# Own jobs' high and low row groups: combined by two evictions and an add, then transposed, in place of a combining matmul

### What is the reference?

```python
xn = rmsnorm(x, g_mix)
(mq, mk, mv, mo, mi, mf, aq, ak, av, iq, ik, iw, cq, gt) = split_in(xn @ w_in)
# three branches: mLSTM (mq mk mv mo mi mf), sparse attention (aq ak av iq ik iw), memory attention (cq, mem_k, mem_v)
proj = jnp.einsum('btnc,ncd->btnd', branches, w_branch)
gates = jax.nn.sigmoid(gt.reshape(B, T, N_BRANCH, D_MODEL))
merged = jnp.sum(gates * proj, axis=2)
h = x + merged @ w_out
u = rmsnorm(h, g_ffn) @ w_up          # then a causal conv of width 3, silu(gate) * value
y = h + (silu(gate) * val) @ w_down   # then a final RMSNorm
```

### What was edited?

It concerns 33 of the 63 own jobs: all but `out`, `up` and `down`. Their stationary gets 20 columns of zeros between the two groups, so that the low group's rows begin at partition 64 of the bank (108 rows in place of 88). ScalarE evicts the two groups with two instructions, the low one into the 512 columns that the context jobs also use for their sample rows; VectorE adds the two in SBUF a unit later; the turn is then four plain transposes of 44x128. GpSimd rotates 44 rows in place of 88, and the turn of `aq` and `iq` comes a unit later. The room for the wider tiles is taken from the ring of weight slots, which has 9 in place of 10. Cut from the diff are the norm's factors and sums for the new rows, semaphores, waits for the zeros, and tables no longer used.

```diff
+LO = 64
+HL = LO + R
+SUMMED = ("cq", "mq", "mo", "g", "aq", "iq", "br0", "br1", "br2")
...
-NR, NH = 15-5, 5
+NR, NH = 9, 5
...
     for j in JOBS:
+        if j.name in SUMMED:
+            put(j.last + 1, ("add_rows", j))
+    for j in JOBS:
         if j.kind == "own":
-            late = 3 if j.name in ("aq", "iq") else 2 if j.name[0:2]=="br" else 2 if j.name=="out" else 2 if j.name=="up" else 2 if j.name=="down" and j.i<3 else 2
+            late = 4 if j.name in ("aq", "iq") else 2 if j.name[0:2]=="br" else 2 if j.name=="out" else 2 if j.name=="up" else 2 if j.name=="down" and j.i<3 else 2
...
         r = Region(REST, END)
-        xo, xst = r("x_own", [KT, R]), r("x_own_parts", [KT, H2], F32R)
+        xo, xst = r("x_own", [KT, R]), r("x_own_parts", [KT, HL], F32R)
...
         at = r.off
-        bst = [r(f"branch_parts{b}", [8, H2], F32R) for b in range(3)]
+        bst = [r(f"branch_parts{b}", [8, HL], F32R) for b in range(3)]
...
-        ROWS = [H2 if j.name != "down" else 2 * RF for j in OWN]
+        ROWS = [HL if j.name in SUMMED else H2 if j.name != "down" else 2 * RF for j in OWN]
+
+        def rows_read(eng, j):
+
+            before = max((i for i in JOBS if (i.name in SUMMED or i.kind == "ctx") and i.last < j.last), key=lambda i: i.last, default=None)
+            if before is not None:
+                eng.wait_ge(s.ctx_out if before.kind == "ctx" else s.added, before.n + 1)
         INPUT = {"br0": 0, "br1": 1, "br2": 2}
...
-                m = 2 * RF if j.name == "down" else H2
+                m = ROWS[j.n]
                 out = G[j.banks[0]][0:m, :]
...
             def turn(j):
 
-                pe.wait_ge(s.evicted, j.n + 1)
+                pe.wait_ge(s.added if j.name in SUMMED else s.evicted, j.n + 1)
                 if j.name in ("aq", "iq"):
                     pe.wait_ge(s.roped, 1 + [("iq", 0), ("aq", 0), ("aq", 1)].index((j.name, j.i)))
                 if j.n:
...
+                if j.name in SUMMED:
+                    for f in range(4):
+                        last = turn_(TB[:, f * R:f * R + R], gs[0:R, j.n % 2, f * P:f * P + P])
+                    last.then_inc(s.turned, 1)
+                    return
                 for f in range(4):
                     last = mm(TB[:, f * w:f * w + w], gs[0:m, j.n % 2, f * P:f * P + P], both)
                 last.then_inc(s.turned, 1)
...
                     m = ROWS[j.n]
+                    if j.name in SUMMED:
+                        if j.n >= 2:
+                            act.wait_ge(s.turned, j.n - 1)
+                        hi, lo = gs[0:R, j.n % 2, :], lo_rows[0:R, :]
+                        if j.name in INPUT:
+                            act.copy(hi, G[j.banks[0]][0:R, :])
+                            rows_read(act, j)
+                            ins = act.copy(lo, G[j.banks[0]][LO:HL, :])
+                        else:
+                            act.wait_ge(s.inv, 1)
+                            act.activation(hi, G[j.banks[0]][0:R, :], ACT.Identity, scale=v1[0:R, 2, :])
+                            rows_read(act, j)
+                            ins = act.activation(lo, G[j.banks[0]][LO:HL, :], ACT.Identity, scale=v1[LO:HL, 2, :])
+                        ins.then_inc(s.evicted, 1)
+                        return
                     if j.n >= 2:
                         act.wait_ge(s.turned, j.n - 1)
                     out, in_ = gs[0:m, j.n % 2, :], G[j.banks[0]][0:m, :]
-                    if j.name in ("out", "down") or j.name in INPUT:
+                    if j.name in ("out", "down"):
                         ins = act.copy(out, in_)
                     else:
-                        v = v2 if j.name == "up" else v1
-                        act.wait_ge(s.inv, 5 if j.name == "up" else 1)
-                        ins = act.activation(out, in_, ACT.Identity, scale=v[0:m, 2, :])
+                        act.wait_ge(s.inv, 5)
+                        ins = act.activation(out, in_, ACT.Identity, scale=v2[0:m, 2, :])
                     ins.then_inc(s.evicted, 1)
                     return
...
-                    act.wait_ge(s.ctx_out, j.n)
+                    rows_read(act, j)
...
+                lo_part(xst[:, :, LO:HL], xg[:, :, :], xst[:, :, 0:R], s.x_st)
+                own_.settle()
+                dve.tensor_copy(sqd[:, R:LO], sqd[:, 0:LO - R])
+                dve.tensor_copy(sqd[:, LO:HL], sqd[:, 0:R]).then_inc(s.own_squares, 1)
...
+            def add_rows(j):
+                dve.wait_ge(s.evicted, j.n + 1)
+                rows = gs[0:R, j.n % 2, :]
+                dve.tensor_tensor(rows, rows, lo_rows[0:R, :], ALU.add).then_inc(s.added, 1)
...
-                lo_part(bst[2][:, 2 * h:2 * h + 2, R:H2], heads(M[2][:, 0:H2], 2), bst[2][:, 2 * h:2 * h + 2, 0:R], s.c_lo)
+                lo_part(bst[2][:, 2 * h:2 * h + 2, LO:HL], heads(M[2][:, 0:H2], 2), bst[2][:, 2 * h:2 * h + 2, 0:R], s.c_lo)
...
-                pool.wait_ge(s.evicted, j.n + 1)
-                x = heads(gs[0:H2, j.n % 2, :], h)[:, :, 0:d // 4].rearrange("p h (e w) -> p h e w", e=2)
-                rotate(x, ropeo[0:H2, 0, at:at + w], ropeo[0:H2, 1, at:at + w], turned_part(H2, h, d, rot[0:H2, :]))
+                pool.wait_ge(s.added, j.n + 1)
+                x = heads(gs[0:R, j.n % 2, :], h)[:, :, 0:d // 4].rearrange("p h (e w) -> p h e w", e=2)
+                rotate(x, ropeo[0:R, 0, at:at + w], ropeo[0:R, 1, at:at + w], turned_part(R, h, d, rot[0:R, :]))
                 pool.sem_inc(s.roped, 1)
...
+                for b in range(2):
+                    pool.memset(f32(bst[b][:, :, R:LO]), 0.0).then_inc(s.gaps, 1)
...
+            pool.memset(f32(xst[:, :, R:LO]), 0.0).then_inc(s.gaps, 1)
+            pool.memset(f32(bst[2][:, :, R:LO]), 0.0).then_inc(s.gaps, 1)
...
```

More of the change, by code:

```diff
@@ L292, in __init__ @@
             sem("c_valued"), sem("c_hi"), sem("c_lo"), sem("if_turned"), sem("gates"), sem("rows"))
-        self.ikeyT, self.ikey_lo, self.ikey, self.keysT, self.keys, self.iw_psum = (
-            sem("ikeyT"), sem("ikey_lo"), sem("ikey"), sem("keysT"), sem("keys"), sem("iw_psum"))
+        self.ikeyT, self.added, self.ikey, self.keysT, self.keys, self.iw_psum = (
+            sem("ikeyT"), sem("added"), sem("ikey"), sem("keysT"), sem("keys"), sem("iw_psum"))
         self.iw, self.logits, self.logits_new, self.relu, self.score, self.squares_read = (
             sem("iw"), sem("logits"), sem("logits_new"), sem("relu"), sem("score"), sem("squares_read"))
-        self.selected, self.k_roped, self.i_roped, self.q_scored, self.q_max, self.q_exp = (
-            sem("selected"), sem("k_roped"), sem("i_roped"), sem("q_scored"), sem("q_max"), sem("q_exp"))
+        self.gaps, self.k_roped, self.i_roped, self.q_scored, self.q_max, self.q_exp = (
+            sem("gaps"), sem("k_roped"), sem("i_roped"), sem("q_scored"), sem("q_max"), sem("q_exp"))
         self.q_prob, self.q_turned, self.q_pT, self.q_valued, self.q_hi, self.q_lo = (
@@ L425, in layer @@
         acc, part = r("merged", [KT, R]), r("merged_part", [4, R])
-        gcols, consts = r("norm_gains", [4, KT]), r("consts", [2 * P + R + H2])
+        gcols, consts = r("norm_gains", [4, KT]), r("consts", [2 * P + R])
         ident, ones = consts[:, 0:P], consts[:, P:2 * P]
-        II, II2 = consts[0:H2, 2 * P:2 * P + R], consts[0:H2, 2 * P + R:2 * P + R + H2]
+        II = consts[0:H2, 2 * P:2 * P + R]
         II42 = r("combine_ffn", [RF])
@@ L432, in layer @@
         flags = r("flags", [2])
-        sqd = r("own_square_sum", [H2])
+        sqd = r("own_square_sum", [HL])
         v1, vm_, vx = r("own_rms", [3, 1]), r("mem_rms", [3, 2]), r("x_rms", [4, 3])
@@ L545, in begin @@
                     pe.wait_ge(s.x_st, 1)
+                    pe.wait_ge(s.gaps, 2)
+                if j.name == "br1" and j.i == 0:
+                    pe.wait_ge(s.gaps, 4)
                 if j.name == "br0" and j.i == 0:
@@ L608, in sums @@
                     pe.wait_ge(s.own_squares, 1)
-                    last = mm(M[0][0:H2, 0:1], sqd[:, :], one)
+                    last = mm(M[0][0:HL, 0:1], sqd[:, :], one)
                 elif i == 1:
@@ L622, in sums @@
                     pe.wait_ge(s.h_square, 1)
-                    last = mm(M[0][0:H2, 0:1], sqd[:, :], one)
+                    last = mm(M[0][0:H2, 0:1], sqd[:, 0:H2], one)
                 last.then_inc(s.summed, 1)
@@ L875, in rms @@
             def rms(i):
-                v, n = ((v1, H2), (vm_, P), (vr, P), (vx, P), (v2, H2), (vf, P))[i]
+                v, n = ((v1, HL), (vm_, P), (vr, P), (vx, P), (v2, H2), (vf, P))[i]
                 act.wait_ge(s.var, i + 1)
@@ L1098, in own_parts @@
                 dve.wait_ge(s.x_hi, 1)
-                lo_part(xst[:, :, R:H2], xg[:, :, :], xst[:, :, 0:R], s.x_st)
+                lo_part(xst[:, :, LO:HL], xg[:, :, :], xst[:, :, 0:R], s.x_st)
                 own_.settle()
-                dve.tensor_copy(sqd[:, R:H2], sqd[:, 0:R]).then_inc(s.own_squares, 1)
```

(15 more changed lines are left out.)

### What did one profiled run look like?

One profiled execution on the slowest core, in us unless ns is written; L12 is line 12 of the kernel. 1 busy time (PEld: TensorE's weight loads), 2 busy tenths in 40 slices (PEclk: granted clock), 3 DMA queues, 4 the chain that ended last, 5 costly groups with the idle time before them and its releaser, 6 DMA issues.

```text
span 1082.9 us, 12713 instructions; the slowest of 8 cores (1072.2 to 1082.9 us)
## 1 busy us (share of the span) xinstructions
PE 942.6 (87%) x4385; PEld 658.7 (61%) x4385; DVE 864.6 (80%) x1109; ACT 740.6 (68%) x976; POOL 47.9 (4%) x79
## 2 busy tenths in 40 slices
PE   5799999999998999999999998878777877777786
PEld 5697767877766776777785575444444444434343
DVE  4968877666997777767749999989888888987786
ACT  5546656676656775567647787888787887866674
POOL 0200011250000000200000000000000000000000
PEclk9899997999998999999989998898998999999998
DMA  9989887996996889479999999999999999999994
GB/s 277 311 256 332 240 248 231 282 307 206 288 298 228 280 296 313 146 264 316 328 330 338 314 343 323 341 330 330 323 339 330 326 334 334 332 334 332 332 335 140
DMA packets 88999, 321.74 MB, mean 297 GB/s; under 512 B 10407, under 2 KB 10611, under 8 KB 88424
## 3 DMA queue, kind: packets, MB, share of 16 engines
q1 hardware_dynamic: 86488, 312.69, 88.6%
q0 software_dynamic: 2448, 8.25, 2.4%
HBM read 316.48 MB, written 4.42 MB: 296 GB/s over the span
## 4 chain that ended last, share of the span: by engine, by line
PE 46%; DMA 25%; DVE 20%; ACT 5%; issue 3%; SPq 1%; ACTq 0%; DVEq 0%
PE bank L530 45%; DVE w_lo L1079 9%; DMA w_raw_late<-in_w 9%; DMA w_raw<-in_w 8%; DMA w_raw_more<-in_w 8%; ACT w_hi L845 3%; DVE w_lo_more L1079 2%; DVE w_lo_late L1079 1%; PE bank L533 1%; ACT conv L950 1%; DVE score L1326 1%; DVE conv L1237 1%; DVE top L1324 1%; DVE conv L1231 1%; SPq L497 0%
## 5 line engine op out<-in xcount | busy, mean ns | idle before, releaser
L1079 DVE TENSOR_TENSOR w_lo<-w_raw,w_hi 128x1024 fp32r<-128x1024 f32 (+1 forms) x449 | 532.9, 1220 | 122.8 <-ACT w_hi L845 119.6
L845 ACT CAST w_hi<-w_raw 128x1024 fp32r<-128x1024 f32 (+1 forms) x449 | 455.5, 1042 | 158.9 <-PE bank L530 83.2
L530 PE MATMUL bank<-w_hi,h_parts 128*88 128x512 f32 x352 | 157.3, 447 | 57.2 <-DVE w_lo L1079 28.9
L530 PE MATMUL bank<-w_hi,x_own_parts 128*88 128x512 f32 x336 | 137.1, 408 | 3.0 <-DVE w_lo L1079 3.0
L530 PE MATMUL bank<-w_lo,x_own_parts 128*88 128x512 f32 x336 | 134.0, 399 | 0.0
L530 PEld LDWEIGHTS bank<-w_hi,h_parts 128*88 128x88 f32 x352 | 59.6, 169 | 118.6 <-DVE w_lo L1079 45.8
L1079 DVE TENSOR_TENSOR w_lo_more<-w_raw_more,w_hi 128x1024 fp32r<-128x1024 f32 x83 | 99.1, 1221 | 16.0 <-ACT w_hi L845 15.6
L530 PE MATMUL bank<-w_hi,y_parts 128*84 128x512 f32 x176 | 75.2, 427 | 27.8 <-DVE w_lo L1079 16.8
L845 ACT CAST w_hi<-w_raw_more 128x1024 fp32r<-128x1024 f32 x83 | 85.0, 1047 | 18.0 <-DMA w_raw_more<-in_w 15.9
L530 PE MATMUL bank<-w_lo,h_parts 128*88 128x512 f32 x188 | 81.4, 433 | 0.0
L530 PE MATMUL bank<-w_hi,x_hi 128*128 128x512 f32 (+2 forms) x192 | 74.2, 386 | 3.8 <-DVE w_lo L1079 3.7
(11 more groups left out here) (333 smaller groups left out, 1488.7 us busy)
## 6 DMA issues: line engine op xcount, KB each, us to landing
w_raw<-in_w SPq DMA_DIRECT2D x441, 512.0 KB, 8.9
w_raw_more<-in_w SPq DMA_DIRECT2D x83, 512.0 KB, 14.1
w_raw_late<-in_w SPq DMA_DIRECT2D x56, 512.0 KB, 16.2
w_raw<-in_w SPq DMA_DIRECT2D x8, 344.0 KB, 8.2
mem_raw<-in_memT SPq DMA_DIRECT2D x4, 512.0 KB, 10.8
x_raw<-in_xT SPq DMA_DIRECT2D x2, 1024.0 KB, 10.2
mem_kT<-in_cache_mem_kT POOLq DMA_DIRECT2D x1, 1024.0 KB, 12.1
cache_mem_v<-in_cache_mem_v POOLq DMA_DIRECT2D x1, 1024.0 KB, 15.9
```

What stands on the lines that cost most here:

```text
L530: return pe.matmul(out, lhsT, rhs, start=first, stop=last)
L845: act.copy(whi[:, u % NH, 0:FLOATS[u]], raw_of(u)).then_inc(s.w_hi, 1)
L1079: dve.tensor_tensor(lo_of(u), raw_of(u), f32(whi[:, u % NH, 0:FLOATS[u]]), ALU.subtract).then_inc(s.w_lo, 1)
```

### How long did it take before?

| | |
|---|---|
| time, median of 3 runs | 1083.18 us (lowest 1082.77) |
| profiled execution | 1084.68 us, span of the slowest core 1082.9 us |
| PE busy | 942.6 us (87%), weight loads 658.7 us (61%) |
| VectorE busy | 864.6 us (80%) |
| ScalarE busy | 740.6 us (68%) |
| DMA | 321.74 MB, mean 297 GB/s |

### What was expected?

Before 560 us mostly TensorE's matmuls, in selection rounds VectorE, then transfers were taken to bound the kernel. Shorter turns save 5 to 10 us, adds give back 3 to 4: about 5 us less, 1078 us, range 1066 to 1094.

### Did it help?

The edit cost 4.5% of the run time.

The changed kernel took 1133.38 us (median) beside 1082.97 us for the kernel before: 1.0449 times as long, 95% interval 1.0381 to 1.0517. Run a second time beside the kernel before, it was 1.0358, interval 1.0340 to 1.0375 (1123.88 against 1084.88 us). The profiled execution took 1138.19 us; its eight cores ended between 1101.5 and 1136.4 us, those of the kernel before between 1072.2 and 1082.9 us.

The account below looks back on a forecast made before the run.

Parts of the forecast that it names:

- few turns wait: At the turns: the sum comes about 4.3 us after the job's last matmul, the usual following units last 4.6 us.
- the first 560 us: All 33 changed jobs run there, with the chain of waits mostly through TensorE's matmuls, in selection rounds through VectorE.
- The ring of 9 matters little: Weight slots, 9 in place of 10: little effect while TensorE, not the transfers, holds the slots.
- The transposes save: TensorE at each turn: 0.25 to 0.45 us saved, 8 to 15 us for 33, 5 to 10 where TensorE sets the pace.
- The 108-row stationary: TensorE's weight loads: the wider stationary costs nothing where the matmul hides the load.
- A microsecond lost early: Before 560 us: each microsecond won or lost should be one at the end, as transfers then run at 330 GB/s.
- A second eviction: ScalarE: about the 680 ns of the first, 22 us in all, mostly in time in which the engine waits.
- The add was put at 0.6 us: VectorE: 512 elements a row, 20 us in all, mostly in waiting time; 3 to 4 us given back.
- The strongest way to the other side: Turns wait about 1 us in each of 33 jobs, shorter ring can't refill; near 1105 us; slower by over 2%: 0.10.

### Why was the prediction wrong?

The prediction was about 5 us less, 1078 us, from 1066 to 1094. The kernel became about 4% slower: 1133.38 against 1082.97 us the first time, 1123.88 against 1084.88 us the second.

**The main cause.** The turn on TensorE waits for a sum that comes too late. ScalarE evicts two row groups, VectorE adds them, and the add stands on VectorE behind the split of the next unit, which itself waits for ScalarE to be done with both evictions. TensorE reaches the turn two units after the job and stood idle for 40.9 us in front of the transposes on the slowest core (2.8 us in front of the same jobs' turns before). Two runs show that the price is the sum's place, between the split ahead of it and the turn that awaits it, and not the add's work. In the kernel before, with its ring, its rows and its matmul turn, one VectorE pass put at the same place and awaited by the turn made it 1.0265 times as long (1.0174 to 1.0356). And with the add moved ahead of that split and the turn a unit later, the changed kernel took 1096.49 us beside 1123.88 us unmoved. Moving the add alone left 14.7 us of these waits and a ratio of 1.0162.

**What else is in the loss.** The slowest core of the profile ended 53.5 us later than that of the kernel before. Longer waits at the turns make 38 us of it, more time at TensorE's lower clock level some 11 us, and a stretch of 160 us at a granted clock of 0.81 some 13 us, both estimated from the spacing of the matmuls; the shorter transposes take 13 us off. That is 49 us, and the rest is not told apart. The four cores without the stretch at 0.81 waited as long at the turns (39.5 to 42.6 us) and were 24 to 38 us late at the end of the changed jobs, so the waits are the main cause with or without it.

**The step that failed: "few turns wait".** The prediction set about 4.3 us for eviction, eviction, split, split and add against 4.6 us for the two units that follow, a context unit of 16 matmuls and one of four. The first number was close: in the last stretch of own jobs the chain takes 4.0 us, from the first eviction's start at 657.54 to the add's end at 661.51, and 4.5 us from the job's last matmul. The second number does not hold for the jobs that have no context unit behind them. By the order of the units eight such jobs stand in a row at the end, with 1.8 us of matmuls between job and turn. These eight waited 20.8 us, half of the whole; in all, 18 of the 33 turns waited. The prediction put all 33 jobs into the first 560 us, but in the kernel before the turns of these eight stand from 575 to 613 us. The prediction also took every engine to be free on time. Where a context unit did follow, ScalarE was sometimes still waiting for a weight transfer when the job ended (1.72 us ahead of its rounding of a unit at 549.48, behind which the evictions stood), or VectorE and ScalarE were at the softmax of the sparse attention (one wait of 5.8 us at 342 us). An eviction alone asks one engine to be on time, a sum asks two, in a row.

**"The ring of 9 matters little" was off too, by less.** With nothing changed but the ring, the kernel took 1.0152 times as long (1.0079 to 1.0225); in the two executions without a pair of cores at a lower mean clock it lost 6 to 8 us, more than the 5 us that the change was to gain. ScalarE waited 44.1 us for transfers from 60 to 540 us in place of 18.5. In the changed kernel, whose TensorE waits elsewhere, it waited 18.5 us there as well (14.9 to 26.1 over the cores), so little of that kernel's loss is likely to be the ring's; this was not tried. The prediction argued from a mean: that TensorE, not the transfers, holds the slots. Between context units the own units run at 0.92 us each (four matmuls 0.23 us apart), while 512 KB at 330 GB/s take an estimated 1.6 us, and the slots are what bridges that.

**What held.** The transposes save 0.39 us a turn (0.47 against 0.86; predicted 0.25 to 0.45), 13 us of TensorE for 33 turns. The 108-row stationary costs nothing that shows: with it and the ring of 9, eviction and turn as before, the kernel took 1.0162, with the ring of 9 alone 1.0152. A microsecond lost early was a microsecond at the end, as forecast: from the first matmul of `out`, the job behind the changed ones, the two kernels took 472.6 and 472.5 us. A second eviction costs as much as the first, 685 ns beside 680. The add was put at 0.6 us and took 0.68. The Trainium skill's page "VectorE: DVE Perf Modes", section "The TRN2 errata", gives a formula for a float32 add that comes to 691 ns at 512 elements; the 676 ns of most adds here lie 2% below that.

**The strongest way to the other side was named rightly and priced too low.** It said that the turn waits about 1 us in each of 33 jobs and that the kernel then ends near 1105 us. The wait came out at 1.24 us a job (40.9 over 33), in 18 of them, and the cores without a stretch at 0.81 ended at 1101.5 to 1115.9 us. What it left out is the clock: after many of the gaps TensorE ran some microseconds at its lower level. A wait of 1.75 us was followed by matmuls 0.43 us apart for 5 us, in place of 0.23. Such stretches made some 42 us where the kernel before had 18; nearly half of the 24 us more, some 11 us, is lost time. The Trainium skill's page "TensorE: Matmul & The Clock Gate", section "Part 1: The HAM clock gate", says that the engine's default state is the throttled one and that sustained activity releases it. The granted clock agrees: it fell to 0.50 at 554.5 us, in that wait, and rose at 561.3 us, with TensorE busy without a gap since 554.8 us. Waits of 2.2 to 2.7 us at 647, 654 and 661 us brought no fall.

**What stays open.** With the add early and the turn a unit later, the changed kernel (1.0106) was no faster than the kernel before with a ring of 9 (1.0152, from 1.0079 to 1.0225), as far as the interval tells, though TensorE was busy 10 us less (934.4 against 944.6 us; VectorE 19 us and ScalarE 25 us more). The traces show where most of the 13 us saved in the transposes went: from 60 us to the first matmul of `out`, TensorE stood idle for 34.9 us, with the ring of 9 alone for 22.8 us. Sums that still came late make 5 us of that difference, a second eviction 3 us. No run removes these waits. The stretches at 0.81 have no known cause. In the first four executions of the changed kernel a pair of cores always had a mean granted clock between 0.907 and 0.919, in the second four once, which may be why 1.0449 and 1.0358 differ; whether the change makes them more frequent is not shown. The changed kernel with a ring of 10 was not tried, since its wider tiles take that room.

### What carries over to other kernels?

When a result goes from one hop (evict, then use) to two (evict, then combine on another engine, then use), write down the queue position of each hop, not only its duration: here one awaited VectorE pass of 0.68 us a job, behind a weight split, cost the kernel before some 29 us (1.0265). Check the distance between producer and consumer for the jobs with the least work in between, not for the usual ones. And price a prefetch slot by the bursts that it bridges; the mean rate hides them.

### What did the runs show of the hardware that was not expected?

A gap of 1.75 us was followed by 5 us at half the clock, so a wait in front of TensorE can cost more than twice itself; waits of 2.7 us at 654 and 661 us were followed at full clock. Single pairs of cores had a stretch at a granted clock of 0.81, with matmuls 0.26 us apart: cores 0 and 1 from 196 to 348 us and cores 4 and 5 from 351 to 513 us in one execution of the changed kernel, cores 6 and 7 from 317 to 476 us in one with the early add, while the other cores of the die stood mostly at 1.00. Two executions with nothing but the ring of 9 changed and one of the kernel before had a pair with a mean clock of 0.92 as well, so the wider stationary is not needed for it; what brings it was not found.
